# A two-block model: expert units moved between stages, and one weight slab loaded a stage earlier into a buffer of its own

## The edit

Sixteen of the first half's units go from the search in the second half's route stage (`SETS_J` 3 to 2, over 16 steps) to the beginning of the second half's merge (`BG_MERGE[0]` 54 to 70, `PLAN_ONE` 150 to 166). Twelve of the second half's units go from the second block's output merge (48 to 36) to its input projection (72 to 84); which units are TensorE's stays the same there (`TO_ATTENTION` is kept at 200), and by the formula six of the sixteen moved units of the first half go from TensorE to VectorE. The Gelu of the MLP stage is issued at the up tile 8 rather than 9. The first slab of the second half's projection gets a buffer and a semaphore of its own, and its load is issued in the first half's norm stage, behind the query slabs; it lasts through the second half's projection, which allocates only one other slab.

```diff
-PLAN_ONE = (128, 128, 150, 8)
+PLAN_ONE = (128, 128, 166, 8)
-SETS_S, SETS_Q, SETS_F, SETS_J = 5, 8, 16, 3
+SETS_S, SETS_Q, SETS_F, SETS_J = 5, 8, 16, 2
-PLAN_TWO = (20, 72, 22, 86, 48, 8, 8, 36, 24, 10, 4, 3)
-TO_ATTENTION = sum(PLAN_TWO[:4])
+PLAN_TWO = (20, 84, 22, 86, 36, 8, 8, 36, 24, 10, 4, 3)
+TO_ATTENTION = sum(PLAN_TWO[:4]) - 12
...
                     project(frame, slab_loader, ident, uT, z, xs, xs_meta, bt, bt_meta, bf, cf, dt,
-                            conv, carry, buffers, half, bg, (small_in, 16 * SMALL_LOADS), *choice[1:])
+                            conv, carry, buffers, half, bg, (small_in, 16 * SMALL_LOADS), *early, *choice[1:])
                     end_stage()
+                    if half:
+                        third.close()
...
+                early.append((third.enter_context(nc.sbuf_tensor("in_slab_early", [P, KD, SLAB], F32, side="right"))[:],
+                              sem("in_landed_early", keep=True)))
...
-                norm_turn("ffn_", part_h[half], None, xT, 0, row_gain_dram=t["ln_ffn"], keep=u[half], bg=bg, ahead=first)
+                coming = [] if half else [(early[0][0], t["w_in"][in_slab(O_Z)], early[0][1])]
+                norm_turn("ffn_", part_h[half], None, xT, 0, row_gain_dram=t["ln_ffn"], keep=u[half], bg=bg,
+                          ahead=first + coming)
...
-        slab = [sbuf(ctx, f"in_slab{i}", [P, KD, SLAB]) for i in range(2)]
+        slab = ([early[0]] if half else []) + [sbuf(ctx, f"in_slab{i}", [P, KD, SLAB])[:] for i in range(1 if half else 2)]
...
-        landed = [sem(f"in_landed{i}") for i in range(2)]
+        landed = ([early[1]] if half else []) + [sem(f"in_landed{i}") for i in range(1 if half else 2)]
...
-            for s in range(2):
-                sp.dma_start(slab[s][:], parts[0][0](s)).then_inc(landed[s], 16)
-            slab_loader(sp, [s[:] for s in slab], landed, product, 4, parts)
+
+            for s in range(1 if half else 0, 2):
+                sp.dma_start(slab[s], parts[0][0](s)).then_inc(landed[s], 16)
+            slab_loader(sp, slab, landed, product, 4, parts)
...
-BG_MERGE = (54, 6, 6, 6, 4, 4)
+BG_MERGE = (70, 6, 6, 6, 4, 4)
...
-    GELU_AT = 9
+    GELU_AT = 8
```

More of the change, by code:

```diff
@@ L401, in _program @@
         choice = []
+        third = ExitStack()
+        early = []
         def block_one(half, buffers, lend, bg, plans):
@@ L603, in project @@
 def project(frame, slab_loader, ident, uT, z, xs, xs_meta, bt, bt_meta, bf, cf, dt, constants, carry,
-            buffers, half, bg, constants_in, choice_exp=None, choice_made=None):
+            buffers, half, bg, constants_in, early=None, choice_exp=None, choice_made=None):
     nc, t, sem, sbuf, psum, block, enter, leave, leave_sync = frame
```

## What the kernel has to compute

```python
def first_block(...):
    u = rmsnorm(h, ln_mix) * valid
    z, xs, bs, cs, dt, sb, sc, sx, gates = jnp.split(u @ w_in, split_idx, axis=-1)
    y_ssd = ssd_branch(z, xs, bs, cs, dt, ...)         # conv, silu, chunked scan, group norm, @ ssd_w_out
    y_sc = shortconv_branch(sb, sc, sx, ...)
    g = jax.nn.sigmoid(gates)
    h = h + (g[..., :D_MODEL] * y_ssd + g[..., D_MODEL:] * y_sc) @ w_o
    h = h + peer_ffn(rmsnorm(h, ln_ffn), ...)
    return rmsnorm(h, ln_final)

def peer_ffn(xb, w_q, sub_keys, expert_u, expert_v):   # per token
    q = (xb @ w_q).reshape(-1, 8, 2, 128)
    s = jnp.einsum('thjd,hjkd->thjk', q, sub_keys)
    sv, si = lax.top_k(s, 16)
    cs, ci = lax.top_k(sv[:, :, 0, :, None] + sv[:, :, 1, None, :], 16)
    eidx = ...                                         # of 128 * 128 experts
    g = jax.nn.softmax(cs, axis=-1)
    act = jax.nn.gelu(jnp.einsum('td,thkd->thk', xb, expert_u[eidx]), approximate=False)
    return jnp.einsum('thk,thkd->td', g * act, expert_v[eidx])

def second_block(x, ...):
    proj = rmsnorm_2(x, pre_norm_mix) @ w_in           # windowed attention and latent attention
    x = x + rmsnorm_2(merged @ w_out, post_norm_mix)
    y = jnp.square(jax.nn.relu(rmsnorm_2(x, pre_norm_mlp) @ w_up)) @ w_down
    return x + rmsnorm_2(y, post_norm_mlp)
```

## Where the time went without the edit

| what | before |
|---|---|
| median of 3 runs | 3018.65 us (2995.43 to 3020.5) |
| the profiled execution, its span | 3011.61 us, 3009.9 us |
| busy TensorE, VectorE, GpSimd, ScalarE | 2388.6, 1749.3, 1203.6, 574.8 us |
| expert rows by the software DMA queue | 536.94 MB of 832.05 MB |
| one dot unit, one add unit on VectorE (mean) | 1.223 us, 1.295 us (h), 1.296 us (u) |
| second half's projection with the choice ahead of it, 653 to 920 us | VectorE busy 256.65 of 267.00 us |
| second half's merge, from 1119 us | VectorE's 54 first units end at 1197.7 us, its next work begins at 1239.1 us |

### Its profile

One profiled execution on the slowest core, in us unless ns is written; L12 is line 12 of the kernel. 1 busy time (PEld: TensorE's weight loads), 2 busy tenths in 40 slices (PEclk: granted clock), 3 DMA queues, 4 the chain that ended last, 5 costly groups with the idle time before them and its releaser, 6 DMA issues. The chain is left out here.

```text
span 3009.9 us, 28174 instructions
## 1 busy us (share of the span) xinstructions
PE 2388.6 (79%) x9768; PEld 1673.5 (56%) x9768; DVE 1749.3 (58%) x3622; ACT 574.8 (19%) x1560; POOL 1203.6 (40%) x1058
## 2 busy tenths in 40 slices
PE   6988899889756766997787953875797825999988
PEld 5847788565644445885553742442664312556755
DVE  3315410179998887477777769768777795000510
ACT  4412300112322220000112112311232000112321
POOL 0000000005887677375554866765656672000000
PEclk9998999899978987999898866887968857999999
DMA  3331233338999999799978998998998996242466
GB/s 145 140 129 42 92 139 145 133 114 342 414 392 346 357 357 412 318 417 416 354 278 299 342 411 295 353 341 352 416 364 328 413 409 248 108 162 102 151 238 244
DMA packets 173228, 832.05 MB, mean 276 GB/s; under 512 B 20880, under 2 KB 21136, under 8 KB 156192
## 3 DMA queue, kind: packets, MB, share of 16 engines
q0 software_dynamic: 147456, 536.94, 46.7%
q1 hardware_dynamic: 25632, 293.33, 24.8%
HBM read 828.09 MB, written 2.10 MB: 276 GB/s over the span
## 5 line engine op out<-in xcount | busy, mean ns | idle before, releaser
L1192 POOL DMA_INDIRECT expert_rows<-in_peer_u,chosen x512 | 656.2, 1282 | 1020.6 <-DVE chosen L1768 671.4
L1192 POOL DMA_INDIRECT expert_rows<-in_peer_v,chosen x512 | 544.0, 1062 | 279.3 <-issue 143.6
L1266 DVE SCALAR_TENSOR_TENSOR expert_rows<-expert_rows,u 128x1024 f32<-128x1024 f32 x512 | 603.6, 1223 | 68.1 <-DMA expert_rows<-in_peer_u,chosen 37.5
L2910 PE MATMUL mlp_up<-mlp_xT,mlp_slab 128*128 128x384 f32 (+1 forms) x1024 | 248.3, 399 | 88.4 <-issue 66.8
L1226 PE MATMUL expert_sum<-expert_rows,expert_diag 128*128 128x512 f32 x496 | 244.5, 640 | 31.5 <-ACT expert_diag L1213 24.6
L2910 PEld LDWEIGHTS mlp_up<-mlp_xT,mlp_slab 128*128 128x128 f32 x1024 | 162.7, 199 | 178.6 <-issue 99.3
L1276 DVE SCALAR_TENSOR_TENSOR h<-expert_rows,expert_coef,h 128x1024 f32<-128x1024 f32 x194 | 251.3, 1295 | 14.8 <-DMA expert_rows<-in_peer_v,chosen 5.6
L1276 DVE SCALAR_TENSOR_TENSOR u<-expert_rows,expert_coef,u 128x1024 f32<-128x1024 f32 x190 | 246.3, 1296 | 12.9 <-DMA expert_rows<-in_peer_v,chosen 8.1
L691 PE MATMUL product<-uT,in_slab 128*128 128x272 f32 (+1 forms) x1024 | 237.7, 388 | 8.0 <-DMA in_slab<-in_w_in 8.0
L2901 PE MATMUL mlp_down<-mlp_slab,upT 128*128 128x512 f32 x512 | 226.0, 597 | 15.0 <-issue 15.0
L691 PEld LDWEIGHTS product<-uT,in_slab 128*128 128x128 f32 x1024 | 191.8, 191 | 39.5 <-issue 8.5
(11 more groups left out here) (545 smaller groups left out, 3281.9 us busy)
## 6 DMA issues: line engine op xcount, KB each, us to landing
in_slab<-in_w_in SPq DMA_DIRECT2D x34, 2048.0 KB, 7.6
mix_slab<-in_w_in SPq DMA_DIRECT2D x16, 2048.0 KB, 8.3
mlp_slab<-in_w_up SPq DMA_DIRECT2D x16, 2048.0 KB, 8.5
mlp_slab<-in_w_down SPq DMA_DIRECT2D x16, 2048.0 KB, 7.6
expert_rows<-in_w_in SPq DMA_DIRECT2D x9, 2048.0 KB, 7.6
mix_slab<-in_ssd_w_out SPq DMA_DIRECT2D x8, 2048.0 KB, 8.3
out_slab<-in_w_out SPq DMA_DIRECT2D x6, 2048.0 KB, 7.9
mix_slab<-in_sc_w_out SPq DMA_DIRECT2D x4, 2048.0 KB, 8.3
```

The source lines that it names most:

```text
L1192: pool.indirect_dma_start(out=self.row(n), out_offset=None, in_=self.tables[0 if dot else 1], in_offset=bass.IndirectOffsetOnAxis(ap=picks ...
L1266: dve.scalar_tensor_tensor(self.row(n), self.row(n), 1.0, u, ALU.mult, ALU.mult, accum_out=dot).then_inc(self.rows_used, 1)
L2910: ins = pe.matmul(bank[n % UPS][:, 0:W], slab[i % R][:, k, j * P:(j + 1) * P], xT[:, k, :], start=k == 0, stop=k == KD - 1)
```

## On the chip

Run time went up by 0.59%.

The changed kernel takes 3038.35 us (median) where the kernel before takes 3019.86 us beside it: a ratio of 1.0059, 95% interval 1.0043 to 1.0076. It is 0.6% slower, 18.5 us, where 20 us faster was forecast.

The account below looks back on a forecast made before the run. The kernel was taken as bound in turn by VectorE, the expert rows' DMA and TensorE's instruction supply. Terms 0 - 13 + 10 - 15 + 5 - 7 = -20 took 3018.65 to about 2999 us, range 2966 to 3028.

Parts of the forecast that it names:

- The early slab: Second half's projection: TensorE's 13.7 us wait at its start goes, but the scan behind still waits for VectorE; about 0.
- Sixteen units fit into VectorE's 41 us of idle time at the head of the merge: Merge head: 16 dots, 20 us, fit VectorE's 41.27 us idle; starved stretch grows by up to 20 us, half taken, +10.
- The search gives back 13 us: Search: it loses ten VectorE adds of 1.295 us and six of TensorE's sums; about -13 us.
- Twelve units in the second block's projection cost 5 us: Second block's projection: twelve dots, 15 us, fit VectorE's 17.24 us idle; the starved stretch may lengthen, +5 us.
- Twelve adds fewer in the output merge give back 15 us: Behind the second block's output merge: TensorE waits 45.0 us for VectorE in two waits; twelve adds fewer, -15 us.
- The earlier Gelu ends the row stream sooner, -7 us: MLP: VectorE's 15.87 us wait shortens and the row stream, behind which TensorE starves, should end earlier; -7 us.
- The forecast's way to the other side: Merge and projection starved stretches grow 20 + 15 us, Gelu wins nothing: +7, some search time not regained, about 3035 us.

## Looking back

### Why it became slower, and where the prediction failed

The main cause, shown both ways: in the MLP stage the Gelu was issued one up tile earlier. Done alone to the kernel before, that makes it slower by a ratio of 1.0059 (1.0019 to 1.0099), 18 us, which is all of the change's loss; taken out of the changed kernel, the rest stands at 0.9983 (0.9963 to 1.0003) of the kernel before. The Gelu sets the start of 128 adds on VectorE, whose rows (the expert rows of `v`) stream in at 410 GB/s. While they stream, TensorE and ScalarE are starved: their instructions come with even gaps between them that name no engine. In the MLP before, 32 matmuls in a row stood exactly 2.80 us apart, the last of them the third line here:

```profile
2419.78 0.80 PE L2910 MATMUL mlp_up<-mlp_xT,mlp_slab 128*128 128x384 f32 x1 [2.00 <-issue]
2422.58 0.80 PE L2910 MATMUL mlp_up<-mlp_xT,mlp_slab 128*128 128x384 f32 x1 [2.00 <-issue]
...
2503.78 0.80 PE L2910 MATMUL mlp_up<-mlp_xT,mlp_slab 128*128 128x384 f32 x1 [2.00 <-issue]
```

In the changed kernel's MLP ScalarE's Relus, each of which drains one up tile, stand 44.8 us apart, where 5.2 us is their distance when fed. With the Gelu at tile 9, ScalarE has just drained tiles 9 to 11 (5.2 us apart) when its starving begins; at tile 8 the drains of tiles 8 to 11 fall into the stream, and TensorE, with two banks for them, stands too. By the two traces, the adds began 15 us sooner after the MLP's first product (60.5 us instead of 76.0), but ended only 4 us sooner (235.4 us instead of 239.5). TensorE was fed again 6 us sooner (230.1 us instead of 235.8), but had 46 matmuls more left of the three slabs (126, not 80), 15 us of work: that makes the 9 us by which the stretch is longer there. Over all traces the three slabs took 277 to 292 us in five kernels with tile 8 and 269 to 270 us in two with tile 9.

That the stream of rows starves the engines is shown by pacing it: with at most three rows in flight beside the MLP, at a DMA share of 0.75, the first three slabs of the MLP took 144.6 us instead of 279.0, with no idle time by issue at all. (The kernel as a whole took 0.9972 of the kernel before: TensorE then waited 110 us for the slower adds.) What the stream holds back is not shown. A high DMA share is not enough by itself. The changed kernel's projection in the second block has both side by side (the stretch, its length, busy us and instructions of TensorE, its weight loads, VectorE, ScalarE and GpSimd, the granted clock, DMA share, GB/s):

```profile
1715.00:1753.70 38.70, 9.58 (x18) 4.97 (x19) 31.30 (x51) 0.00 (x0) 27.26 (x27) 0.54 1.03 410
1753.70:1790.00 36.30, 35.21 (x157) 30.24 (x156) 30.82 (x53) 2.98 (x5) 29.29 (x24) 0.97 1.02 415
```

In the first, the rows' queue alone takes the whole share (1.03 by itself); in the second it takes 0.75 and the slab loads 0.27. Whether that lets TensorE run, or TensorE's running lets the slabs load, no run tells. That it is the fetch of instructions is a guess. The Trainium skill, "Runtime: NRT & Kernel Launch", section "Instruction fetch mechanics", says that a sequencer fetches its next 16 KiB block of instructions through a DMA queue of its own. The trace agrees on the queue: the profile counts 78 packets of 1.28 MB in one instruction queue, 16.4 KB each. They go with TensorE: one for 250 of its 19488 matmuls and weight loads in the whole kernel. But the trace speaks against the arrival of a block as the end of each gap: in the 112 us of the starved MLP before, that queue moved no packet at all, while TensorE executed 43 matmuls and 41 weight loads. The same section calls the cost of crossing into a new block mostly hidden; no run here isolates that cost.

The prediction, step by step:

- **The early slab (the first weight slab of the second half's projection, loaded a stage ahead) gains nothing, since the scan behind it waits 48.0 us for VectorE.** Right. The wait for the slab, 13.7 us, went and the scan began at 921.2 us, before at 920.0.
- **Sixteen units fit into VectorE's 41 us of idle time at the head of the merge, at a price of +10 us for a longer starved stretch.** Right in mechanism and nearly in size. The head (up to the first mixing product) took 98.4, 98.9, 101.7 and 102.0 us in four traces with 54 units and 121.7, 109.2, 106.9 and 112.7 in four with 70: 12 us more on average, 23 in the profiled execution. Spread between the mixing products instead, the same units cost 1.3% more, as TensorE then waited for VectorE.
- **The search gives back 13 us.** Too little: 213 to 215 us became 191 to 193, so 22 us. VectorE's ten adds make up the 13; the six sums taken from TensorE were named and put at nothing, without a reason. In the trace they stand in the path: a step of the search with one such sum in it takes 6.7 us, one with none 3.9 us, and VectorE waits for ScalarE's scores at most of these steps. The 16 steps went from 122.9 to 108.8 us; the other 8 us were won behind them.
- **Twelve units in the second block's projection cost 5 us.** Mis-sized: about 18 us in every trace that has them (169.2 to 171.6 as against 152.1 to 152.8). VectorE's 17 us of idle time ahead of the latent heads was no room. What ended it is a root of ScalarE that comes 4 us behind ScalarE's last drain of the projection, and with twelve units more that drain came 164.4 us after the stage's first transpose, not 146.4. In the changed kernel's trace it was late because TensorE starved a second time, for 28 us. In the kernel with the Gelu back at tile 9, TensorE was done at 1795 us, as early as before, and only ScalarE's last drain was late, at 1816.5. The loss was the same.
- **Twelve adds fewer in the output merge give back 15 us.** Wrong, 0 to 1: the stage took 103.3 to 104.2 us in five traces with 36 units and 104.2 to 105.7 in three with 48. The wait of TensorE behind that stage was put down to those adds because it names VectorE. But they stood behind the stage's mark, while TensorE had its last 30 us of products to do, and VectorE waited for ScalarE after them anyway, 9.7 us with them and 23.5 us without.
- **The earlier Gelu ends the row stream sooner, -7 us.** Wrong, and the step that turned the sign: +18 us by the time of the kernel with that alone. VectorE's 15.87 us wait did go to 0.38. What failed was the reading of it as time on the path. It had been time in which ScalarE and TensorE were still fed, and the stream, begun sooner, took that from them and ended only 4 us sooner.

The forecast's way to the other side, both starved stretches growing in full and nothing won in the MLP, 3035 us, came close in time (3038), but by luck: it put the Gelu at nothing and still counted 15 us won in the output merge. The forecast's own range ended at 3028 us, below that way's 3035. With the measured sizes the sum is 0 + 12 - 22 + 18 + 0 + 18 = +26 us, less 3 us or so that the attention gains, where 18.5 were measured. The parts are known to some 10 us each: single traces scatter that much, and the ratios of the kernels with the merge's or the second block's units put back (1.0110, 1.0021) have intervals that overlap the changed kernel's.

### What to carry to other kernels

Where background gathers fill the DMA engines, suspect them for idle time of TensorE that the profile calls "issue", with instructions at an even distance. One run with fewer transfers in flight settles it, as it did here. Then let the other engines run ahead, start the stream late, or keep fewer transfers in flight, and count the stream's length into every engine's path. Idle time of the engine that consumes the stream is not room as such; look at what ends the idle time, and whether that engine is fed. And a wait that names VectorE is only shortened by taking away the work that stands directly ahead of what is waited for: follow VectorE's own order back from there to its last idle time, and nothing ahead of that counts.

### What the runs showed of the hardware that was not expected

- While expert rows streamed at 410 GB/s (DMA share 1.03) beside the MLP of the kernel before, TensorE executed 43 matmuls in 112 us, 2.80 us apart for the most part, and the granted clock in that stretch was 0.53. In the changed kernel ScalarE was starved in the same way, one Relu in 44.8 us. VectorE, with 91 instructions in the same 112 us, was busy throughout.
- In the merge the starved stretch grew with the units: 29 us with 54 units and 59 us with 70 at its head. There and in the MLP the stretch ended within some 10 us of VectorE's last unit, in both kernels.
- At a DMA share of 0.75 (273 GB/s) with three rows in flight neither TensorE nor ScalarE starved beside the MLP, and the granted clock was 1.00. The price was 348 us for the 128 adds instead of 175 us. A depth between three and sixteen was not tried.
- A full DMA share did not always starve TensorE: at 1.02 (415 GB/s), with slab loads among the rows, it executed 157 matmuls in 36.3 us at a clock of 0.97.
